# Fourier steps between units of the key and value products, output products on alternate pairs, modulation pieces beside the query chunks

**Profile.** How to read it: one execution, slowest core, us unless ns; L and a number is a source line. 1 busy time by engine, 2 the same in 40 slices (tenths; PEclk the granted TensorE clock), 3 DMA queues, 4 the chain that set the end, 5 groups by cost and what they waited for, 6 DMA issues and landing times.

```text
span 1013.9 us, 13509 instructions
## 1 busy us (share of the span) xinstructions
PE 952.4 (94%) x5353; PEld 713.6 (70%) x5353; DVE 614.7 (61%) x821; ACT 422.1 (42%) x612; POOL 164.9 (16%) x101
## 2 busy tenths in 40 slices
PE   4999999989999999998999989998998999999996
PEld 4997777878999999987988746766776334333332
DVE  4568778786766777757558627786557232333333
ACT  4645953654544434336533425555323221212112
POOL 5001000000000000000758944454000000000000
PEclk9999999999999999999999999999997999999998
DMA  9745788544568777775645842223695799999992
GB/s 334 258 145 179 257 302 322 178 158 165 177 247 296 274 279 273 251 248 166 215 165 197 292 163 71 103 84 135 230 370 249 282 421 420 420 420 420 421 418 96
DMA packets 79873, 255.99 MB, mean 252 GB/s; under 512 B 4503, under 2 KB 8350, under 8 KB 66366
## 3 DMA queue, kind: packets, MB, share of 16 engines
q1 hardware_dynamic: 77200, 248.59, 66.0%
q0 software_dynamic: 1632, 5.04, 1.6%
q10 hardware_dynamic: 974, 1.45, 0.4%
HBM read 254.01 MB, written 1.05 MB: 252 GB/s over the span
## 4 chain that ended last, share of the span: by engine, by line
PE 77%; DVE 11%; DMA 4%; ACT 3%; issue 3%; POOL 2%; ACTq 0%; POOLq 0%; DVEq 0%
PE gemm_ps L1264 11%; PE gemm_ps L825 7%; PE gemm_ps L827 7%; PE gemm_ps L826 7%; PE gemm_ps L829 7%; PE gemm_ps L831 7%; PE gemm_ps L830 7%; PE gemm_ps L1310 6%; PE mix_ps L825 2%; PE mix_ps L826 2%; PE mix_ps L827 2%; DVE w_lo L486 2%; POOL w_lo L486 2%; DMA ring<-in_w_in_dram 2%; PE mix_ps L1320 1%
## 5 line engine op out<-in xcount | busy, mean ns | idle before, releaser
L480 ACT ACTIVATE w_hi<-ring 128x1024 fp32r<-128x1024 f32 (+2 forms) x222 | 227.1, 1034 | 244.5 <-PE gemm_ps L831 93.8
L486 DVE TENSOR_TENSOR w_lo<-ring,w_hi 128x1024 fp32r<-128x1024 f32 (+2 forms) x174 | 203.0, 1186 | 110.0 <-ACT w_hi L480 109.1
L829 PE MATMUL gemm_ps<-acts,w_hi 128*128 128x256 f32 x640 | 185.8, 290 | 7.7 <-DVE acts L1864 3.0
L825 PE MATMUL gemm_ps<-w_hi,acts 128*128 128x512 f32 (+2 forms) x448 | 175.4, 391 | 12.0 <-DVE w_lo L486 4.0
L830 PE MATMUL gemm_ps<-acts,w_hi 128*128 128x256 f32 x640 | 183.0, 286 | 0.0
L831 PE MATMUL gemm_ps<-acts,w_lo 128*128 128x256 f32 x640 | 183.0, 286 | 0.0
L827 PE MATMUL gemm_ps<-w_hi,acts 128*128 128x512 f32 (+2 forms) x448 | 170.2, 380 | 0.0
L826 PE MATMUL gemm_ps<-w_lo,acts 128*128 128x512 f32 (+2 forms) x448 | 169.9, 379 | 0.0
L486 POOL TENSOR_TENSOR w_lo<-ring,w_hi 128x1024 fp32r<-128x1024 f32 x48 | 128.9, 2704 | 82.8 <-ACT w_hi L480 82.7
L829 PEld LDWEIGHTS gemm_ps<-acts,w_hi 128*128 128x128 f32 x640 | 124.9, 195 | 10.1 <-issue 5.8
L830 PEld LDWEIGHTS gemm_ps<-acts,w_hi 128*128 128x128 f32 x640 | 125.0, 195 | 1.5 <-issue 1.2
(11 more groups left out here) (361 smaller groups left out, 1297.8 us busy)
## 6 DMA issues: line engine op xcount, KB each, us to landing
ring<-in_w_in_dram SPq DMA_DIRECT2D x56, 1024.0 KB, 6.1
ring<-in_w_mod_dram SPq DMA_DIRECT2D x32, 1024.0 KB, 5.4
ring<-in_w_ffn_in_dram SPq DMA_DIRECT2D x20, 1024.0 KB, 6.9
late_ring<-in_w_exp_down_dram SPq DMA_DIRECT2D x20, 1024.0 KB, 14.1
late_ring<-in_w_exp_gate_dram SPq DMA_DIRECT2D x18, 1024.0 KB, 14.0
late_ring<-in_w_exp_up_dram SPq DMA_DIRECT2D x18, 1024.0 KB, 11.9
ring<-in_w_ffn_out_dram SPq DMA_DIRECT2D x11, 1024.0 KB, 5.6
ring<-in_w_exp_up_dram SPq DMA_DIRECT2D x9, 1024.0 KB, 13.4
```

Of the source, the lines that this page charges most:

```text
L480: nc.scalar.activation(part(w_hi, u), raw_unit(u), ACT.Copy).then_inc(hi_made, 1)
L486: eng.tensor_tensor(part(w_lo, u), raw_unit(u), part(w_hi, u), ALU.subtract).then_inc(lo_made[unit["maker"]], 1)
L825: mm(dst, xh, wh, start=a_, stop=False, skip_group_check=True)
L829: mm(dst, wh, xh, start=a_, stop=False, skip_group_check=True)
```

**Timings so far.**

| what | value |
|---|---|
| time, median of 3 runs (lowest to highest) | 1013.52 us (1013.13 to 1015.2) |
| profiled execution | 1015.71 us, span 1013.9 us |
| busy: PE, PEld, DVE, ACT, POOL | 952.4, 713.6, 614.7, 422.1, 164.9 us |
| granted TensorE clock, mean | 0.982 |
| chain that ended last | PE 77%, DVE 11%, DMA 4%, ACT 3%, issue 3%, POOL 2% |
| remainder of one unit on GpSimd (L486, POOL) | 2704 ns |
| rounding of one unit on ScalarE (L480, ACT) | 1034 ns |
| a piece of w_in, issue to landing | 6.1 us (median) |
| split of the last query unit on POOL, end; query products on PE, end | 512.1 us; 516.9 us |

**Computes.**

```python
sh1, sc1, g1, sh2, sc2, g2 = split(silu(c) @ w_mod + b_mod, 6)      # modulation
h_c = modulate(rmsnorm(ctx, norm1_g), csh1, csc1)                     # keys, values of the context
h_l = modulate(rmsnorm(x, norm1_g), sh1, sc1)
q, k, v, f, ga, gf = split_proj(h_l @ w_in)    # widths 1024, 1024, 1024, 512, 1024, 1024
q, k = axial_rope(q), axial_rope(k)
heads = softmax-difference attention of q on the 512 keys and values
attn = (rmsnorm(heads, subln_g) * (1 - lam_init)).reshape(n, 1024)
fg = f.reshape(b, n, 4, 128)
four = fftn(fg, axes=(tokens, channels), norm='ortho').real           # the Fourier branch
y = sigmoid(ga) * (attn @ w_attn_out) + sigmoid(gf) * (four @ w_four_out)
x = x + g1 * (y @ w_out)
x = x + g2 * hier_moe(modulate(rmsnorm(x, norm2_g), sh2, sc2))        # 16 experts, top 2
```

**Modification.** The Fourier chunk moves ahead of the key chunks, and the modulation pieces are placed anew: one fewer in the first block's feed-forward part, then two and three behind the query chunks, one behind the second key chunk and one behind each value chunk. Rotations 0 and 1 go between units of the Fourier chunk, the others between units of the key and first value chunks as before, and the Fourier steps of group g between units of the key and value chunks, all through the banks PM 2 and 3. VectorE reads the five pieces of the queries before the first rotation. The output products lose the two steps that the gate spreads took, so the attention output product begins on the pair of step y + 2 and not y + 3, and the spreads go to PM 2 and 3. Four idle products are put behind the third spread, one quarter of the x_low rows goes ahead of the ranks, and a few remainders in the first block are made earlier.

```diff
-FFN_MODS = (5, 5, 4)
-LAST_MODS = 7
+FFN_MODS = (5, 4, 4)
+LAST_MODS = {"q": (2, 3), "k": (0, 1), "v": (1, 1)}
...
-    for name, start, n in (("q", Q_OFF, 2), ("k", K_OFF, 2), ("v", V_OFF, 2), ("f", F_OFF, 1), ("g2", GA_OFF, 4)):
+    for name, start, n in (("q", Q_OFF, 2), ("f", F_OFF, 1), ("k", K_OFF, 2), ("v", V_OFF, 2), ("g2", GA_OFF, 4)):
         for i in range(n):
             out.append((name, cols(w_in2, start + COL * i)))
-            if name in ("q", "k", "v", "f"):
-                out += next_mods(1)
+            if name in LAST_MODS:
+                out += next_mods(LAST_MODS[name][i])
...
-        spread_steps = (step["y"] + 2, step["y"] + 5, step["mod_g2"], step["mod_g2"] + 1)
+        spread_steps = (step["mod_g2"], step["mod_g2"] + 1)
...
+        def spread_to(n):
+            return PM[:, 2 + n, :] if n < 2 else bank(spread_steps[n - 2], 1)
...
+            def fourier_tokens(g):
+                pe.wait_ge(sem("four_rows"), 2)
+                if g >= 1:
+                    pe.wait_ge(sem("four_A"), g)
+                for t in range(TT):
+                    last = mm(PM[:, 2, :], FN[:, t, g * P:(g + 1) * P], dft[:, t, :], start=(t == 0), stop=(t == 1))
+                last.then_inc(sem("four_1"), 1)
+
+            def fourier_channels(g):
+                pe.wait_ge(sem("four_A"), g + 1)
+                if g >= 1:
+                    pe.wait_ge(sem("four_B"), g)
+                mm(PM[:, 3, 0:SEQ], tab("dft_cos"), DT[:, g % 2, 0:SEQ], start=True, stop=False)
+                mm(PM[:, 3, 0:SEQ], tab("dft_nsin"), DT[:, g % 2, SEQ:512], start=False, stop=True).then_inc(sem("four_2"), 1)
+
+            def ropes(j):
                 return [lambda: rope_products(j), lambda: rope_products(j + 1)]
 
-            for j in range(2):
-                rope_products(j)
+            def fourier(g):
+                return [lambda: fourier_tokens(g), lambda: fourier_channels(g)]
+
+            pair_free_wait(pe, step["f"])
+            product(index["f"][0], rows(step["f"], lambda t: tokens(0, t)), after_unit=ropes(0))
             for c in range(2):
                 pair_free_wait(pe, step["k"] + c)
-                product(index["k"][c], four_cols(step["k"] + c, 0), after_unit=pieces_between(2 + 2 * c))
+                product(index["k"][c], four_cols(step["k"] + c, 0), after_unit=ropes(2 + 2 * c) + fourier(c))
             for c in range(2):
                 pair_free_wait(pe, step["v"] + c)
-                product(index["v"][c], rows(step["v"] + c, lambda t: tokens(0, t)), after_unit=pieces_between(6) if c == 0 else ())
-            pair_free_wait(pe, step["f"])
-            product(index["f"][0], rows(step["f"], lambda t: tokens(0, t)))
-
-            pe.wait_ge(sem("four_rows"), 2)
+                product(index["v"][c], rows(step["v"] + c, lambda t: tokens(0, t)), after_unit=ropes(6) + fourier(2) if c == 0 else fourier(3))
             pe.wait_ge(sem("rope_done"), 8)
...
             for half in range(2):
-                pair_free_wait(pe, y0 + 3 + half)
-                quarter("ao", 0, half, y0 + 3 + half, 0, after_unit=[lambda: gate_spread(0)] if half == 0 else ())
+                pair_free_wait(pe, y0 + 2 + half)
+                quarter("ao", 0, half, y0 + 2 + half, 0)
...
+            def keep_clock(n):
+                for i in range(n):
+                    mm(bank(spread_steps[0], 0)[:, 0:SEQ], ident, x[:, 0, 0:SEQ], start=True, stop=True)
...
             gate_spread(2)
+            keep_clock(4)
...
-            lo_of("ao_a", 0)
             for half in range(2):
+                lo_up_to(units_of[index["ao_a"][0]][half])
                 p = step["y"] + half
...
+            mod_dots(sum(LAST_MODS["q"]))
             for j in range(8):
-                if j in (0, 2, 4, 6):
-                    mod_dots(1)
...
+                if j == 5:
+                    mod_dots(LAST_MODS["k"][1])
+                if j in (3, 5, 7):
+                    take_channels(j // 2 - 1)
+            mod_dots(LAST_MODS["v"][0])
+            take_channels(3)
+            mod_dots(LAST_MODS["v"][1])
+            assert mods_done[0] == len(MODS)
             V_.nop().then_inc(sem("kv_ready"), 4)
...
-            take_gate(step["mod_g2"], 0, G2)
+            x_low_quarter(0, 0)
...
-            for half in range(2):
-                own = slice(half * COL, (half + 1) * COL)
-                for t in range(TT):
...
+            for half, t in ((0, 1), (1, 0), (1, 1)):
+                x_low_quarter(half, t)
+            take_gate(2, G2)
```

More of the change, by code:

```diff
@@ L393, in block_pair_kernel @@
         place = acts[:, 0:8192].rearrange("p (r h k q) -> p r h k q", r=2, h=2, k=KT)
-        four = acts[:, 8192:10240].rearrange("p (h k q) -> p h k q", h=2, k=4)
+        four = acts[:, 4096:6144].rearrange("p (h k q) -> p h k q", h=2, k=4)
         def hidden_at(r):
@@ L490, in block_pair_kernel @@
         n_steps = 0
-        for name, n in (("in", 6), ("gate", 8), ("branch", 8), ("kc0", 1), ("out1", 2), ("kc1", 1), ("ffn", 12), ("ctx2", 2), ("vc", 2), ("q", 2), ("k", 2), ("v", 2), ("f", 1), ("g2", 4),
-                        ("y", 6), ("out2", 2), ("mod_g2", 2)):
+        for name, n in (("in", 6), ("gate", 8), ("branch", 8), ("kc0", 1), ("out1", 2), ("kc1", 1), ("ffn", 12), ("ctx2", 2), ("vc", 2), ("q", 2), ("f", 1), ("k", 2), ("v", 2), ("g2", 4),
+                        ("y", 4), ("out2", 2), ("mod_g2", 2)):
             step[name] = n_steps
@@ L573, in last_product @@
             steps = {"branch": step["branch"] + 4 * c + 3, "out1": step["out1"] + c, "kc": step["kc1" if c else "kc0"],
-                     "fo": step["y"] + 1, "ao_b": step["y"] + 3 + c, "out2_b": step["out2"] + c}
+                     "fo": step["y"] + 1, "ao_b": step["y"] + 2 + c, "out2_b": step["out2"] + c}
             of = {"ffn_g": gate_step, "ffn_u": up_step}
@@ L632, in load_first @@
                         load_late(FIRST + slot)
-                    for p in (step["y"] + 3, step["y"] + 4):
+                    for p in (step["y"] + 2, step["y"] + 3):
                         sp.wait_ge(freed[p % 2], 2 * (p // 2 + 1))
@@ L756, in gate_diagonal @@
                 else:
-                    p = spread_steps[n - 1]
-                    pool.wait_ge(made[p % 2], 2 * (p // 2) + 2)
+                    pool.wait_ge(sem("gate_spread"), n)
                 own = gate_cols[:, n // 2, 4 * (n % 2):4 * (n % 2) + 4]
@@ L1058, in rope_products @@
                 mm(PM[:, j % 2, :], tab("turn"), RAW[:, j % 2, :, :], start=True, stop=True).then_inc(sem("rope_rot"), 1)
-            def pieces_between(j):
+            dft = tab("dft_tok", TT, 512)
+            def fourier_tokens(g):
[5 more added lines that the diff above has]
+                last.then_inc(sem("four_1"), 1)
@@ L1146, in gate_spread @@
             def gate_spread(n):
-                p = spread_steps[n]
-                pair_free_wait(pe, p)
+                if n >= 2:
+                    pair_free_wait(pe, spread_steps[n - 2])
                 pe.wait_ge(sem("diagonal"), n + 1)
-                mm(bank(p, 1), ones, DIAG.rearrange("p k n -> p (k n)"), start=True, stop=True).then_inc(made[p % 2], 2)
+                mm(spread_to(n), ones, DIAG.rearrange("p k n -> p (k n)"), start=True, stop=True).then_inc(sem("gate_spread"), 1)
+            def keep_clock(n):
+                for i in range(n):
+                    mm(bank(spread_steps[0], 0)[:, 0:SEQ], ident, x[:, 0, 0:SEQ], start=True, stop=True)
             def half_turn(name, src, rows_sem, half):
@@ L1170, in _ @@
             for half in range(2):
-                pair_free_wait(pe, y0 + 3 + half)
-                quarter("ao", 0, half, y0 + 3 + half, 0, after_unit=[lambda: gate_spread(0)] if half == 0 else ())
+                pair_free_wait(pe, y0 + 2 + half)
+                quarter("ao", 0, half, y0 + 2 + half, 0)
             pe.wait_ge(cols_dve, 2 * TURN["heads"] + 2)
-            quarter("ao", 1, 0, y0 + 3, 0)
-            quarter("ao", 1, 1, y0 + 4, 0, after_unit=[lambda: half_turn("y2", Y, "y_rows", 0)])
+            quarter("ao", 1, 0, y0 + 2, 0, after_unit=[lambda: gate_spread(0)])
+            quarter("ao", 1, 1, y0 + 3, 0, after_unit=[lambda: half_turn("y2", Y, "y_rows", 0)])
+            gate_spread(1)
             pe.wait_ge(cols_dve, 2 * TURN["y2"] + 1)
@@ L1179, in _ @@
             quarter("out2", 0, 0, step["out2"], 1)
-            gate_spread(1)
+            pe.wait_ge(sem("gate_rows"), 2)
             half_turn("y2", Y, "y_rows", 1)
@@ L1649, in _, with take_rope @@
             take_v("vc", 1, 0)
-            for j in range(8):
+            def take_rope(j):
                 name, c = ("q", "k")[j // 4], j % 4 // 2
                 p = step[name] + c
-                hi_for(name, c)
                 if j >= 2:
@@ L1661, in _, with take_tokens, hi_at @@
                 act.nop().then_inc(freed[p % 2], 1)
[L1662 to L1666, removed]
+            def take_tokens(g):
+                act.wait_ge(sem("four_1"), g + 1)
```

(86 more changed lines are left out.)

**Outcome.** Change in run time: -1.1%.

The kernel after took 1004.69 us and 1002.06 us, the kernel before 1013.55 us (median of four, 1013.13 to 1015.2). The ratio is 0.989, 95% interval 0.986 to 0.992, so the change makes the kernel about 11 us faster (8 to 14 us within the interval). Two further executions of the kernel after, at 1361.56 and 3317.74 us, were disturbed and are left out; in four more executions of it later none was.

What follows compares the result with a forecast made beforehand. The prediction took TensorE, busy 94% of the span, to set the time. Its terms, -4.5 - 4 + 3.5 + 1 - 3 - 1 - 1 = -9 us on 1013.5, gave 1004.5 us, range 999 to 1010.

Steps and rivals of the forecast that it cites:

- the x_low quarter: Before the experts: one quarter of the 4.24 us x_low block moves ahead of the ranks, saving 1 us.
- The Fourier steps' waits: Fourier block: waits for ScalarE's copies and VectorE's split are covered between key and value units, saving 4.5 us.
- The waits for GpSimd's remainders: Query, key and value products: TensorE's 2.4 + 2.3 us of waits for weight remainders shrink, saving 4 us.
- The Fourier chunk's load would come late: Fourier chunk: first piece loads only after the last query piece is split, behind three modulation pieces, adding 3.5 us.
- The attention would wait 1 us for the last value copies: Start of the attention: it now follows the last value copy directly, adding 1 us.
- The output products would gain 3 us: Attention output products: the alternate pair avoids the 2.22 us wait and most slow matmuls behind it, saving 3 us.
- Earlier remainders in the first block would save 1 us: First block: weight remainders made earlier, saving 1 us.
- The strongest slower case: Key and value chunks: late rotations delay ScalarE's roundings, waits grow from 4.7 to some 15 us, near 1017 us; slower 0.07.

Runs made afterwards that it cites:

- the middle alone: Kernel before with the Fourier chunk ahead of the key chunks, Fourier steps between units and modulation pieces placed anew; 1008.91 us, ratio 0.9945.

**Why the prediction was right in its time and wrong in some of its terms.**

The main cause of the gain is that TensorE waits less in three separate stretches: most of all from the query to the value products of the second block, then before the first value product of the context, then before the output products. The kernel before with the Fourier steps and modulation pieces moved alone ran 1008.91 us against 1015.02 (ratio 0.9945), with the first block's remainders changed alone 1010.51 us (0.9967), with the output products changed alone 1013.49 us (0.9985). By the ratios that is 5.6 + 3.3 + 1.5 = 10.4 us of about 11. The kernel after with the Fourier steps put back in one block ran 1009.19 us against 1004.38.

The total forecast, 9 us, with 1004.5 us and a range of 999 to 1010, met 1004.69 and 1002.06 us, and 1004.38 us in the repetition. That it came so close is partly luck. The waits that the change adds were taken some 5 us too small (about 7.5 and 2.2 us against 3.5 and 1), the output products and the x_low quarter 2.5 us too large (1.5 and 0 against 3 and 1), and the waits that the change takes away in the middle and in the first block were too small by more than both together (an estimate: the middle alone gave 5.6 us with the 9.7 us already paid, so some 15 us went there and not 8.5).

- *The Fourier steps' waits, 4.5 us, would be covered.* Right in mechanism. With the steps put back in a block the steps' own waits returned (2.7 us for ScalarE's copies, 1.0 us for the split). The term was too small: the block also brought a wait of 2.6 us at a value chunk, whose piece of weights had landed late, and half-clock products behind it. The kernel was 4.8 us slower in time, and that stretch 6.8 us longer. Products between the units also give such a load time to arrive, which the forecast booked elsewhere, under the remainders.
- *The waits for GpSimd's remainders, 4.7 us, would mostly go.* That TensorE waits for weight remainders at the query, key and value units, and that the change takes this away, was right: none of these waits is left but the one of the next point. The forecast took their size from one trace. In two other traces with the same middle they are larger, one alone 4.37 us with slow products behind it, and the stretch is 2.3 us longer.
- *The Fourier chunk's load would come late, 3.5 us.* The step was right and its size less than half of what came. The load is issued when the last query unit is split, at 508.96 us, and the unit's remainder is ready at 518.23 us: 4.85 us of wait, and 2.7 us more because the next products run at 0.43 us, not 0.23 us. The forecast priced the wait and not the clock behind it. With one modulation piece ahead of the Fourier chunk and not three, the wait is gone, that stretch is 6.1 us shorter (110.1 against 116.2 us), and the kernel ran 1000.11 us, where the kernel after had 1004.38 us.
- *The attention would wait 1 us for the last value copies.* The wait came and was 2.17 us. The term left out what else ScalarE has to do: in its timeline, kernel after, a rounding of the gate chunk starts at 594.08 us, just as the last value product ends, and the copies only follow at 595.04 us:

```profile
594.08 1.06 ACT L480 ACTIVATE w_hi<-ring 128x1024 fp32r<-128x1024 f32 x1 [0.69 <-DMA ring<-in_w_in_dram]
595.04 1.06 ACT L1449 ACTIVATE arena<-gemm_ps 128x512 f32<-128x512 f32 x2
```

- *The output products would gain 3 us.* The wait of 2.22 us did go, and the stretch fell from 71.9 to 68.7 us, but the part alone was worth 1.5 us in time (ratio 0.9985, 0.9971 to 0.9999). Later waits take back 0.3 to 1.2 us, by which trace one compares with. And the half-clock products behind the old wait, some 2 us in the trace of the kernel before, don't follow it in every run: of three traces with this wait two have them (granted clock 0.57 behind it) and one has full pace behind 2.23 us of wait. The failed step is to take them as a fixed cost.
- *Moving a quarter of the x_low rows (remainders that the products gathering the experts' tokens read) ahead of the ranks would save 1 us.* It saved nothing: from the router's first turn to the first expert product the kernel takes 25.5 us before and 26.0 us after, and 24.7 to 26.3 us over all eight traces, in the four with this part and in the four without alike. The failed step is to take the x_low block of 4.24 us for the path. In the trace of the kernel before TensorE waited for it only 0.53 us, so no more could be won:

```profile
782.79 1.20 PE L1247 MATMUL mix_ps<-arena_rounded,x_low 128*128 128x256 f32 x8 [0.53 <-DVE x_low L2377]
```

In the three other traces without this part TensorE never waits for it, and the chain there goes through TensorE's own 32 gathering products, 5.6 to 6.0 us long, as it does in the kernel after (start, us, what), where the moved quarter runs while TensorE makes the ranks' products:

```profile
764.86 0.19 DVE st L2397
765.12 1.05 DVE x_low L2363
766.40 0.20 DVE st L2407
...
769.10 5.54 PE mix_ps L1259 x32
```

The idle products that came with it fill a part of TensorE's wait for the router (3.46 us before, 1.22 us after), and the five pairs of small products behind it start 0.22 to 0.24 us apart and not 0.42 to 0.45 us, but the whole stretch isn't shorter. Where that goes isn't shown.
- *Earlier remainders in the first block would save 1 us.* They saved 3.3 us alone. The term stood in the forecast without rows and was too small. In the trace of the kernel before VectorE makes four remainders between the last feed-forward hidden layer and the context's columns:

```profile
461.46 4.62 DVE L486 TENSOR_TENSOR w_lo<-ring,w_hi 128x1024 fp32r<-128x1024 f32 x4
```

A feed-forward product waits 1.26 us for the first of them, and the first value product 1.52 us for the columns made behind them. With the first block changed alone one remainder stands there (1.22 us), both waits are gone and the stretch is 24.1 us and not 27.2 us. In the kernel after no wait is left between 440 and 483 us. A wait of 1.25 us at 442 us went for another reason, the modulation piece that was taken from the feed-forward part.
- *The strongest slower case, a ring wait of over 4 us that recurs at the key and value chunks,* didn't come: in the kernel after the wait stands at the Fourier chunk alone, and no remainder is waited for at a key or value unit.

What stays open: why the half clock follows one wait of 2.2 us and not another. The 1.7 us between before and after in the expert stretch is such a dip of one trace, not the change. How far the average of each kernel holds such dips wasn't measured apart.

**What to carry to other kernels.**

Where small dependent products stand in a block, place them between the units of a large product: it hides their waits (here 3.7 us came back when the steps were put in a block again) and gave a late load of the large product time as well (2.6 us). When pieces of another kind go through the same ring, count ring positions: a chunk that stands as many pieces behind its neighbour as the ring has slots can't be loaded before that neighbour is consumed, here 4.85 us of wait plus 2.7 us of half clock with three pieces between in a ring of four, and none of it with one piece. Before a step is moved off a path, see how long the next engine really waits for it, and in more than one trace: here 0.53 us in one and nothing in three, where 1 us was forecast.

**What the runs showed of the hardware.**

VectorE is slowed by GpSimd to two to four times its duration. A modulation dot product, which reads the ring and a row buffer, takes 1.28 us alone and 3.42 us while GpSimd makes remainders. A rotation's three operations take 0.69 us each while GpSimd is idle. While it makes remainders, the one that reads TensorE's banks and a table stays at 0.69 us, and the ones with two operands in SBUF grow to as much as 2.8 us. Timeline of VectorE, kernel after:

```profile
506.55 3.41 DVE L1933 CUSTOM_DVE_ANT_0 ring<-ring,c_rows,feat_cols 128x1024 f32<-128x1024 f32 x1
...
511.10 1.27 DVE L1933 CUSTOM_DVE_ANT_0 ring<-ring,c_rows,feat_cols 128x1024 f32<-128x1024 f32 x1
...
525.48 0.69 DVE L2227 TENSOR_TENSOR arena<-arena,tables_sb 128x512 f32<-128x512 f32 x1
...
542.58 0.69 DVE L2225 TENSOR_TENSOR arena<-mix_ps,tables_sb 128x512 f32<-128x512 f32 x1
543.30 2.04 DVE L2227 TENSOR_TENSOR arena<-arena,tables_sb 128x512 f32<-128x512 f32 x1
545.37 2.77 DVE L2228 TENSOR_TENSOR arena<-arena 128x512 f32<-128x512 f32 x1
```

GpSimd is splitting through 508.89 us and idle until 515.87 us, which is where the dot products fall to 1.27 us. It is idle again from 525.2 to 528.8 us, where the row of 0.69 us lies, and busy at 542 to 548 us. The Trainium skill, "GPSIMD Engine Reference", section "1. Specifications", says that GpSimd shares its SBUF interfaces with VectorE and lists instructions with two SBUF inputs among those that contend. The trace agrees: 3.42 against 1.28 us with two SBUF inputs, and 0.69 us unchanged with one.

The clock costs as much as short waits do. After the wait of 4.85 us the granted clock stood at 0.50 for some 5 us, which cost 2.7 us. The Trainium skill, "TensorE: Matmul & The Clock Gate", section "What's actually happening", gives two levels, 1.2 GHz as the idle state and 2.4 GHz once busy. The products here show just these two paces, 0.43 and 0.23 us. A wait of 2.2 us is followed by the lower one in some traces and not in others: before the output products a granted clock of 0.57 stands behind 2.22 us of wait in the kernel before, and 1.00 behind 2.23 us in the kernel with the first block changed alone.
